# Three places of a three-layer transformer kernel: the order of small copies and products in the sparse stage, and copies moved in the retention and gated stages

**Profile.** The page is one execution under the profiler, slowest core; times in us unless marked ns, Lnnn a source line. Parts: engine busy times, 40 slices in busy tenths (PEclk is TensorE's granted clock), DMA queues, the critical chain, the costliest instruction groups (busy, mean ns, idle before and its releaser), DMA issues.

```text
span 2092.7 us, 31674 instructions
## 1 busy us (share of the span) xinstructions
PE 2077.5 (99%) x11883; PEld 1819.7 (87%) x11883; DVE 1461.1 (70%) x2383; ACT 1145.1 (55%) x1892; POOL 1236.8 (59%) x763
## 2 busy tenths in 40 slices
PE   9999999999999999999999999999999999999999
PEld 7867889889899989988899898888887888899998
DVE  7973786767588777777776675997577325785773
ACT  6564654654554546456645544446777435645642
POOL 3514665874687778546658744655432554848843
PEclk9999999999999999999999999999999999999999
DMA  4203323333323232332333334322222242333232
GB/s 169 71 12 94 91 93 101 109 102 104 114 71 96 77 110 86 95 99 87 95 93 113 106 89 173 104 82 77 71 71 70 92 135 89 102 101 104 89 109 94
DMA packets 57687, 200.82 MB, mean 96 GB/s; under 512 B 6400, under 2 KB 7168, under 8 KB 57280
## 3 DMA queue, kind: packets, MB, share of 16 engines
q1 hardware_dynamic: 56816, 197.46, 29.9%
q10 hardware_dynamic: 720, 1.34, 0.2%
HBM read 194.32 MB, written 4.19 MB: 95 GB/s over the span
## 4 chain that ended last, share of the span: by engine, by line
PE 59%; DVE 1%; ACT 1%; issue 0%; ACTq 0%; DVEq 0%
PE ps L431 13%; PE ps L432 13%; PE ps L433 13%; PE ps L734 5%; PE ps L736 5%; PE ps L735 5%; PE ps L459 1%; PE ps L460 1%; PE ps L461 1%; PE ps L3005 1%; PE ps L2990 0%; PE ps L3017 0%; DVE ACC L632 0%; PE ps L2992 0%; PE ps L3014 0%
## 5 line engine op out<-in xcount | busy, mean ns | idle before, releaser
L409 POOL TENSOR_TENSOR WL<-WS,WH 128x1024 fp32r<-128x1024 f32 (+1 forms) x240 | 567.5, 2368 | 525.3 <-ACT WH L399 524.8
L431 PE MATMUL ps<-H,WH 128*128 128x512 f32 (+2 forms) x1264 | 492.9, 390 | 1.2 <-DVE H L639 0.7
L432 PE MATMUL ps<-H,WH 128*128 128x512 f32 (+2 forms) x1264 | 490.7, 388 | 0.0
L433 PE MATMUL ps<-H,WL 128*128 128x512 f32 (+2 forms) x1264 | 490.5, 388 | 0.0
L1246 POOL TENSOR_TENSOR WL<-WS,WH 128x512 fp32r<-128x512 f32 x232 | 312.3, 1359 | 226.5 <-ACT WH L857 224.6
L399 ACT ACTIVATE WH<-WS 128x1024 fp32r<-128x1024 f32 (+2 forms) x242 | 248.7, 1029 | 135.5 <-PE ps L433 66.6
L431 PEld LDWEIGHTS ps<-H,WH 128*128 128x128 f32 (+1 forms) x1264 | 237.0, 188 | 51.0 <-issue 2.7
L433 PEld LDWEIGHTS ps<-H,WL 128*128 128x128 f32 (+1 forms) x1264 | 236.9, 187 | 49.4
L432 PEld LDWEIGHTS ps<-H,WH 128*128 128x128 f32 (+1 forms) x1264 | 237.1, 188 | 46.3
L431 PE MATMUL ps<-G,WH 128*128 128x512 f32 x496 | 193.7, 391 | 2.2 <-DVE G L2724 1.4
L432 PE MATMUL ps<-G,WH 128*128 128x512 f32 x496 | 193.1, 389 | 0.0
(11 more groups left out here) (410 smaller groups left out, 4950.5 us busy)
## 6 DMA issues: line engine op xcount, KB each, us to landing
WS<-in_w SPq DMA_DIRECT2D x337, 512.0 KB, 3.5
WS<-in_w SPq DMA_DIRECT2D x24, 384.0 KB, 3.1
xs<-X SPq DMA_DIRECT2D x1, 2048.0 KB, 6.3
X<-xs SPq DMA_DIRECT2D x8, 256.0 KB, 3.7
out<-X SPq DMA_DIRECT2D x8, 256.0 KB, 2.0
X<-in_sg SPq DMA_DIRECT2D x1, 1344.0 KB, 5.6
X<-in_x ACTq DMA_DIRECT2D x4, 256.0 KB, 6.0
X<-in_x SPq DMA_DIRECT2D x4, 256.0 KB, 5.5
```

The source lines that it names most:

```text
L409: e.tensor_tensor(lo, raw, hi.bitcast(F), ALU.subtract).then_inc(*P.sig("w_lo", i))
L431: e.matmul(out, lh, rh, start=start, stop=False)
L432: e.matmul(out, lh, rl, start=False, stop=False)
L433: return e.matmul(out, ll, rh, start=False, stop=stop)
```

**Timings so far.**

| | before |
|---|---|
| time, median of 3 (lowest to highest) | 2094.62 us (2094.16 to 2095.47) |
| the profiled execution: time, span | 2094.45 us, 2092.7 us |
| TensorE busy | 2077.5 us, 99% |
| VectorE busy | 1461.1 us, 70% |
| ScalarE busy | 1145.1 us, 55% |
| GpSimd busy | 1236.8 us, 59% |
| granted TensorE clock | 1.0 throughout |

**Computes.**

```python
def block(args):                       # sparse stage, one block of 128 queries
    qb, qib, wb, tb = args
    ...
    logits = jnp.einsum('bqhd,bqkd->bqhk', qb, k_sel).astype(jnp.float32)
    logits = jnp.where(valid[:, :, None, :], logits, -jnp.inf)
    p = jax.nn.softmax(logits, axis=-1).astype(v_sel.dtype)
    return jnp.einsum('bqhk,bqkd->bqhd', p, v_sel)
...
return o @ w_out                       # eight output features of 128 columns, "aout" in the kernel
```

```python
ret = (intra + cross.swapaxes(0, 1)).reshape(bsz, seq, B_HEADS, B_DV)      # retention stage
ret = rms_norm(ret, out_g.reshape(B_HEADS, B_DV)).reshape(bsz, seq, dv)
y = ret * jax.nn.silu(g.astype(jnp.float32))
return y.astype(h.dtype) @ w_out                                           # "bout"
```

```python
log_1m_beta = jnp.where(mask, jax.nn.log_sigmoid(-z), 0.0)                 # gated stage, third branch
cs = lax.cumsum(log_1m_beta, axis=3)
log_a = jax.nn.log_sigmoid(z) + (cs[..., -1:] - cs)
a = jnp.where(mask, jnp.exp(log_a), 0.0)
outs.append(jnp.einsum("bhqk,bhkd->bhqd", a.astype(v.dtype), v[:, :, :ctx]))
```

**Change tried.**

- Sparse stage, TensorE: in each step the values' products come ahead of the turn. The first four rows of a third output feature (feature 2) are computed after the last step, before the wait for the last values; ScalarE rounds that feature's weights in step 36.
- Retention stage, weights of "bout": for the first unit of heads 0, 1 and 2 the low part is made in two instructions of half the width, and the first feature waits for the first half only. One copy for head 0 (`u2` of the first gate pair) comes ahead of two others; one copy (`p5` of the second pair) comes ahead of the rounding of y and waits for the row of the head before.
- Gated stage, VectorE: in each step of the attention the addition to the running sum comes after the low part of the weights.

```diff
--- before.py
+++ after.py
@@ -406,6 +406,10 @@
         P.lo_n += 1
         hi, lo, raw = w_parts(P, i)
         e.wait_ge(*P.at("w_hi", i))
+        if in_halves(P.order[i]):
+            e.tensor_tensor(lo[:, 0:CELL], raw[:, 0:CELL], hi[:, 0:CELL].bitcast(F), ALU.subtract).then_inc(
+                *P.sig("k_sum", ("half", P.order[i])))
+            lo, raw, hi = lo[:, CELL:NXW], raw[:, CELL:NXW], hi[:, CELL:NXW]
         e.tensor_tensor(lo, raw, hi.bitcast(F), ALU.subtract).then_inc(*P.sig("w_lo", i))
 
 
@@ -414,6 +418,11 @@
     if key not in P.index:
         P.index[key] = len(P.order)
         P.order.append(key)
+
+
+def in_halves(key):
+
+    return key[0] == "bout" and key[1] < 3 and key[2] == 0
 
 
 def unit(P, e, key, end):
@@ -422,6 +431,11 @@
     if key not in P.begun:
         P.begun.add(key)
         cells(P, key, 2)
+        if in_halves(key):
+            e.wait_ge(*P.at("k_sum", ("half", key)))
+        else:
+            e.wait_ge(*P.at("w_lo", P.index[key]))
+    elif in_halves(key):
         e.wait_ge(*P.at("w_lo", P.index[key]))
     P.end["cell", key] = end
     return P.cell(key, P.places[key][1])
@@ -1601,6 +1615,8 @@
         e.wait_ge(*P.at("prod", (pair, ready)))
         if name == "p1" and pair[0] == "bg" and pair[1] % 2:
             e.wait_ge(*P.at("c11", ("bg", pair[1] - 1)))
+        if name == "p5" and pair[0] == "qk" and pair[1] % 2:
+            e.wait_ge(*P.at("row", f"r{pair[1] // 2 - 1}"))
         e.activation(dst, src, ACT.Copy).then_inc(*P.sig("ct", (pair, name)))
 
     def value_forms(h, *names):
@@ -1698,10 +1714,13 @@
         part(one, "p1")
         forms(one, "s4")
         part(one, "p5")
+        if h == 0:
+            part(one, "u2")
         decayed(h, 0)
         decayed(h, 1)
         forms(one, "a22")
-        part(one, "u2")
+        if h:
+            part(one, "u2")
         forms(two, "a11", "s1", "s2")
         silu(h, 0)
         forms(two, "a12")
@@ -1747,8 +1766,8 @@
             act_row(P, e, name, False)
             forms(k, "a12", "s3")
             part(k, "p1")
+            part(k, "p5")
             y_high(h, 0)
-            part(k, "p5")
             forms(k, "s4")
             y_high(h, 1)
             part(k, "u2")
@@ -2159,7 +2178,7 @@
 D_LAST = [[qb for qb, z, _ in D_GROUPS if z == s][-1] for s in (0, 1)]
 D_BEFORE = 7
 D_ROUNDS = (2, 3, 6, 1, 3, 4, 2, 3, 4, 3, 1, 7, 7, 5, 4, 5, 0, 0, 3, 0, 4, 0, 1, 3, 8, 0, 6, 8, 0, 1, 7, 7, 5, 4, 4, 4, 4, 4, 4, 4)
-D_OUT = [36, 31]
+D_OUT = [36, 31, D_STEPS]
 D_SECOND = next(k for k, (_, h) in enumerate(D_ITEMS) if h >= 4)
 D_FILLED = sum(len(cuts) + 1 for _, cuts in D_FILL)
 D_PLACE = {"A": (9216, 2048), "E": (11264, 2048), "B": (14336, 1024), "C": (15360, 1024)}
@@ -2401,7 +2420,7 @@
             t = mm3(e, o, d_c(P, 0)[:, cc], d_c(P, 1)[:, cc], r[0], r[1], kt == 0, kt == qb)
         t.then_inc(*P.sig("values", k // 4))
     outputs = [(d_q(P, k, 0), d_q(P, k, 1)) for k in range(8)]
-    outs = [out_steps(m) for m in range(2)]
+    outs = [out_steps(m) for m in range(3)]
     for n in range(D_STEPS):
         if n:
             d_items(n, (0, logits))
@@ -2422,7 +2441,7 @@
                 if m == 0:
                     e.wait_ge(*P.at("o_lo", (D_LAST[0], 0)))
                 next(out)
-        d_items(n, (3, turn), (6, values))
+        d_items(n, (6, values), (3, turn))
     for m, out in enumerate(outs):
         if D_OUT[m] >= D_STEPS:
             next(out)
@@ -2430,7 +2449,7 @@
     for out in outs:
         next(out)
     P.longest_free = False
-    for m in range(2, 8):
+    for m in range(3, 8):
         feature(P, e, ("aout", m), outputs)
 
 
@@ -2544,6 +2563,8 @@
         if n == D_FILLED + 1:
             act_root(P, e, "bst", 4)
         d_items(n, (4, cut), (0, logits), (6, values))
+        if n == D_OUT[0]:
+            hi_to(P, e, P.index.get(("aout", 2), 0) + 1)
         if d_filled(n, True):
             cast(("aq", d_filled(n, True)))
         if d_filled(n):
@@ -3453,9 +3474,6 @@
             z, u = P.ps(("az", k))[:, 0:w], c_soft(P, hd, kt)
             e.wait_ge(*P.at("a_ln", k))
             e.scalar_tensor_tensor(u, z, 0.0, u, ALU.max, ALU.add).then_inc(*P.sig("a_sp", k))
-            if kt < 3:
-                e.wait_ge(*P.at("a_sp", k))
-                e.tensor_tensor(u[:, 128:w], u[:, 128:w], c_soft(P, hd, kt + 1), ALU.add).then_inc(*P.sig("a_sp", (k, 1)))
         if it := c_stage(n, 2):
             k, pr, kt, hd, w = it
             e.wait_ge(*P.at("a_exp", k))
@@ -3464,6 +3482,10 @@
             P.end["ps", ("az", k)] = ("p_split", (k, 1))
         if it := c_stage(n, 1):
             k, pr, kt, hd, w = it
+            u = c_soft(P, hd, kt)
+            if kt < 3:
+                e.wait_ge(*P.at("a_sp", k))
+                e.tensor_tensor(u[:, 128:w], u[:, 128:w], c_soft(P, hd, kt + 1), ALU.add).then_inc(*P.sig("a_sp", (k, 1)))
             if k >= 2:
                 e.wait_ge(*P.at("a_tri", k - 2))
             e.wait_ge(*P.at("v_hi", k))
```

**Effect.** Change in run time: +0.57%.

| | before | after |
|---|---|---|
| time, median | 2094.4 us (2094.16 to 2095.47, 5 executions) | 2106.57 us (2105.75 to 2107.37, 5 executions) |
| ratio, 95% interval | | 1.0057 [1.0042, 1.0071] |
| the profiled execution: time, span | 2094.45 us, 2092.7 us | 2106.57 us, 2104.8 us |
| TensorE busy / idle | 2077.5 / 15.2 us | 2083.4 / 21.4 us |

What follows compares the result with a forecast made beforehand. TensorE was taken to bound the kernel, busy 2077.5 of 2092.7 us, so only its idle time could be won. Gains of 1.5 + 0.3 + 0.4 + 0.6 = 2.8 us gave 2091.8 us, range 2089.2 to 2095.0.

Steps and rivals of the forecast that it cites:

- The gated stage: Gated stage: TensorE's two waits for the low part, 1.5 us in all, partly won by moving one addition behind it; 0.6 us.
- The other side: Later turns and running sums hold up ScalarE, starving TensorE by some 3 us more than is won; 2095 to 2099 us, slower 0.07.
- The values ahead of the turn: Sparse stage: values products fill three turns' waits for VectorE's scaled weights, 1.9 us in all; 1.5 us counted after later turns.
- The third output feature: Sparse stage: the 1.41 us wait for the last values is filled, but feature 3 waits about 1.1 us; 0.3 us won.
- The retention stage: Retention stage: a 0.5 us wait on a copy gives 0.4 us; halving the low part of "bout" wins nothing.

**Why the prediction was wrong.**

The forecast was 2091.8 us, a gain of 2.8 us; the kernel took 2106.57 us, a loss of 12.2 us. Its two terms for the sparse stage were met or exceeded, the one for the retention stage came out in size without being shown, and the fourth had the wrong sign and was 25 times its size.

**The gated stage: this step failed.** The prediction read two waits of TensorE, 1.5 us in all, for the low part of the exponential, saw an addition ahead of that low part in VectorE's program, and took 0.6 us as won by moving the addition behind it. The two waits did go; what the step left out is who else needs the addition. The main cause of the measured outcome is that move. The low part must wait for ScalarE's exponential of the item before; the addition did not have to, and in 14 of 24 cases it was over before that exponential was. Behind the low part it starts only after exponential and low part, and ScalarE's rounding of the sum, VectorE's low part of the sum and TensorE's triangular product, on which the next exponential hangs, all come after it. ScalarE's rounding waited 38.4 us for the addition instead of 16.0 us. From the first exponential to the end of the sum's low part the items took 97.0 us in all instead of 76.4 us (one of those that grew most: 4.14 us instead of 2.73 us), and from the first item's exponential to the last one's 15.2 us more went by, as much as TensorE lost. With the move alone on the kernel before the time was 2109.05 us; with everything but the move it was 2091.38 us, and 2094.63 us for the kernel before beside them. With the old order and only a wait for the exponential put ahead of the addition, the gated attention lost 10.1 us, so the wait alone is enough for most of such a loss. How the 15.2 us divide between that wait and the low part's own work ahead of the addition stays open, because with the wait alone the low part's product came late as well (TensorE waited 5.3 us for it, 1.5 us before the change, and not at all with the full move).

The waits of the kernel before held the warning. VectorE's low part waited 23.2 us in 22 waits for ScalarE, and behind 14 of the 24 additions it still had to wait, so these additions were free. In the other 10 cases ScalarE's rounding already waited for the addition, 16.0 us in all. Both said that the addition should be early. The prediction looked only at the one engine that waited (TensorE) and at the two times it did.

**The other side was named, but at a fraction of its size.** The prediction's strongest way to a loss was that later turns and later running sums hold up ScalarE and starve TensorE, at 2095 to 2099 us, with a chance of 0.07. The running sums did just that, and the turns did not. It was sized as "some 3 us", without following one item round the chain, which grew by 20.6 us over the stage and gave back 5.4 us elsewhere. Nor was the clock in it: after waits of 1.96 and 1.91 us TensorE ran for 3.4 us each at 1.2 in place of 2.4 GHz, 3.4 us of loss in all.

**The values ahead of the turn: right, and too small.** 1.5 us was forecast. TensorE's waits for the turn's operands fell from 3.3 us (1.9 for VectorE and 1.4 for GpSimd's diagonal) to 1.1 us. The prediction counted only the 1.9 us; the wait for GpSimd stood just as directly ahead of a values product (118.19 us, with 2.74 us of values behind it) and was filled as well. Two turns that had not waited before now did, 0.8 and 0.3 us. The forecast's reason for such a cost, turns that come later and hold up the copies behind them, is not what happened: these two started 0.5 and 0.1 us earlier than before (at 122.58 and 123.84 us in place of 123.12 and 123.92), because TensorE had got ahead of VectorE's scaled weights, which VectorE made within 0.1 us of when it had before.

**The third output feature: right in mechanism and size.** The 1.41 us wait for the last values went, and feature 3 waited 1.05 us for its weights, where 1.1 us was worked out from when the cells come free and the 3.9 us that rounding and low part take: 0.36 us won, 0.3 us forecast. Together the two changes in the sparse stage moved the matmuls 2.4 us ahead, 1.8 us being forecast.

**The retention stage: a gain of the forecast's size, not shown to come from the edits.** 0.4 us was forecast, and the matmuls came 0.8 us further ahead, 0.76 us with the gated part put back. In the kernel with the gated move alone, whose retention stage is that of before, the same stretch came 0.4 us ahead too, so that much is variation between executions. The wait of 0.5 us for a copy, from which the term was taken, was still 0.4 us; two shorter waits for copies, 0.5 us together, went, and three new ones for an addition of VectorE, 1.1 us in all, came. No run took the three edits of this stage apart.

**What to carry to other kernels.**

Each engine here works in the order of its program. An instruction that stands ahead of a long wait is free, and the same instruction behind it starts when the wait ends: before moving work past a wait, ask who needs that work, and follow one item round to itself. Here two waits of one consumer, 1.5 us in all, went, and a closed chain grew by 20.6 us. Where work is done ahead on a ring of buffers (the third feature), work out when the next unit's buffers come free before counting the gap as won. And new idle time of TensorE can cost more than itself: here 9.3 us of it came with 3.4 us of lost clock.

**What the runs showed of the hardware that was not expected.**

TensorE's clock fell although no single wait ahead of it was longer than 2.0 us, and neither the longest wait nor the busy time tells when. In the changed kernel it fell to half at about 1591 and 1632 us, after waits of 1.96 and 1.91 us, and TensorE was busy for 8.54 us of the ten from 1580 and again of the ten from 1620; between 1540 and 1550 us TensorE was busy for only 8.35 us, with a wait of 1.49 us, and the clock stayed at 1.00. In the kernel of before with only a wait for the exponential put ahead of the addition it fell at 1548 us after a wait of 1.2 us and stayed at 1.00 after one of 2.05 us at 1632 us.

It also differs from one execution to the next. In its own profile the kernel before had TensorE busy for 8.46 us between 110 and 120 us, and the clock stayed at 1.00. In the kernel with the added wait, with the same code there, TensorE was as busy and the clock was 0.90 and then 0.92 (columns: stretch, length, busy us and count of TensorE, weight loads, VectorE, ScalarE, GpSimd, then TensorE's granted clock; the first row is of the kernel before, the others of the kernel with the added wait):

```profile
110.00:120.00 10.00, 8.46 (x48) 6.45 (x47) 7.27 (x20) 6.18 (x15) 2.71 (x5) 1.00 0.12 47
...
110.00:120.00 10.00, 8.45 (x46) 6.72 (x46) 7.31 (x21) 6.18 (x15) 2.72 (x5) 0.90 0.13 48
120.00:130.00 10.00, 9.32 (x44) 6.18 (x43) 7.20 (x27) 7.43 (x18) 0.00 (x0) 0.92 0.00 0
```

It cost 1.6 us. The 19 executions of the kernel before fall in groups that fit this: eleven at 2094.2 to 2094.8 us with a mean clock of 1.000, six at 2095.9 to 2096.1 us with 0.999, and two at 2097.2 and 2097.6 us with 0.998. Only the kernel with the sparse stage changed and the gated stage put back, whose sparse stage waits less, kept all 10 executions within 0.7 us, at 1.000. That last link was seen and not tested by itself.

VectorE's addition of 128x384 elements took 0.55 us at one place (1592.89 us, GpSimd idle) and 1.63 us at another (1583.42 us, during GpSimd's 2.39 us subtraction from 1582.24); before, one took 2.70 us. Of the changed kernel:

```profile
1582.24 2.39 POOL L413 TENSOR_TENSOR WL<-WS,WH 128x1024 fp32r<-128x1024 f32 x1 [7.53 <-ACT WH L399]
...
1583.42 1.63 DVE L3488 TENSOR_TENSOR SC<-SC 128x384 f32<-128x384 f32 x1
...
1592.89 0.55 DVE L3488 TENSOR_TENSOR SC<-SC 128x384 f32<-128x384 f32 x1
```

The Trainium skill, in "SBUF — State Buffer", section "SBUF: two separate sides", says that a VectorE operation with two SBUF inputs and a GpSimd operation that reads SBUF lock each other out for a whole instruction. These rows agree: the addition ended at 1585.05 us, 0.42 us after GpSimd's end at 1584.63. It does not explain the loss: the 24 additions took 23.4 us in the changed kernel and 24.5 us before.
